# Expert biases split in the routing loop, and a one-item-per-partition table of extra items, in a transformer layer on one core

**Profile.** The page is one execution under the profiler, slowest core; times in us unless marked ns, Lnnn a source line. Parts: engine busy times, 40 slices in busy tenths (PEclk is TensorE's granted clock), DMA queues, the critical chain, the costliest instruction groups (busy, mean ns, idle before and its releaser), DMA issues. The chain is left out here.

```text
span 2607.6 us, 40117 instructions
## 1 busy us (share of the span) xinstructions
PE 2313.7 (89%) x12627; PEld 1596.0 (61%) x12694; DVE 1892.5 (73%) x3313; ACT 1398.8 (54%) x1758; POOL 377.4 (14%) x266
## 2 busy tenths in 40 slices
PE   6996888899898963999999999999999999999993
PEld 4665555455455851577666666667677666666662
DVE  3334666677676457789988778889899987778883
ACT  3231444455555111567766556667767665556663
POOL 3110000000001214012211211212121211111210
PEclk9998999899899975999999999999999999999996
DMA  3001000000001541689887877879889877877874
GB/s 133 24 16 39 6 10 0 17 1 1 2 1 68 177 150 53 241 296 354 319 310 277 291 279 282 329 295 339 317 289 353 318 278 255 279 282 291 322 286 158
DMA packets 107745, 504.39 MB, mean 193 GB/s; under 512 B 11363, under 2 KB 19230, under 8 KB 73790
## 3 DMA queue, kind: packets, MB, share of 16 engines
q1 hardware_dynamic: 88766, 449.16, 44.9%
q0 software_dynamic: 16032, 43.92, 7.0%
q10 hardware_dynamic: 2880, 10.49, 1.0%
HBM read 467.22 MB, written 36.31 MB: 193 GB/s over the span
## 5 line engine op out<-in xcount | busy, mean ns | idle before, releaser
L1940 DVE TENSOR_TENSOR e_lo<-raw,e_hi 128x2048 fp32r<-128x2048 f32 x396 | 903.4, 2288 | 215.2 <-ACT e_hi L1861 214.3
L1861 ACT CAST e_hi<-raw 128x2048 fp32r<-128x2048 f32 x396 | 753.7, 1907 | 287.9 <-PE e_pU L1738 136.5
L1731 PE MATMUL e_pU<-e_hi,e_xhi 128*128 128x512 f32 x1056 | 314.8, 420 | 1.6 <-issue 1.6
L1731 PE MATMUL e_pU<-e_hi,e_xlo 128*128 128x512 f32 x1056 | 288.3, 395 | 0.0
L1738 PE MATMUL e_pU<-e_lo,e_xhi 128*128 128x512 f32 x1056 | 287.0, 394 | 0.0
L1731 PEld LDWEIGHTS e_pU<-e_hi,e_xhi 128*128 128x128 f32 x1056 | 186.2, 191 | 115.3 <-issue 66.1
L1731 PEld LDWEIGHTS e_pU<-e_hi,e_xlo 128*128 128x128 f32 x1056 | 201.5, 191 | 45.8
L1738 PEld LDWEIGHTS e_pU<-e_lo,e_xhi 128*128 128x128 f32 x1056 | 199.9, 189 | 44.3
L1656 POOL DMA_INDIRECT acc<-e_y,e_idx x33 | 62.5, 1893 | 932.5 <-ACT e_y L1884 932.5
L847 PE MATMUL n_pS<-n_k,n_q 96*128 96x512 f32 (+3 forms) x384 | 151.6, 501 | 25.3 <-ACT n_q L1162 14.0
L1731 PE MATMUL e_pD<-e_hi,e_hhi 128*128 128x512 f32 x528 | 159.0, 423 | 1.5 <-DVE e_hlo L1946 1.5
(11 more groups left out here) (372 smaller groups left out, 3685.6 us busy)
## 6 DMA issues: line engine op xcount, KB each, us to landing
raw<-in_moe_w SPq DMA_DIRECT2D x396, 1024.0 KB, 7.7
x_t<-in_x SPq DMA_DIRECT2D x8, 512.0 KB, 3.3
raw<-in_w_out SPq DMA_DIRECT2D x8, 512.0 KB, 6.1
r_x<-in_x SPq DMA_DIRECT2D x8, 512.0 KB, 4.6
acc<-r_h ACTq DMA_DIRECT2D x8, 512.0 KB, 5.3
hn<-r_hn ACTq DMA_DIRECT2D x8, 512.0 KB, 4.4
f_h<-acc SPq DMA_DIRECT2D x8, 512.0 KB, 8.0
out<-f_o SPq DMA_DIRECT2D x8, 512.0 KB, 4.1
```

What stands on the lines that cost most here:

```text
L1731: last = T.matmul(bank(out, b), a[:, k, :], hi[sl][:, c0 + 512 * b:c0 + 512 * b + 512], start=first and a is a_hi and (k, c0) == steps[0], ...
L1861: nc.scalar.copy(hi[sl][:], raw[r][:]).then_inc(hi_ready, 1)
L1940: V.tensor_tensor(lo[sl][:], raw[r][:], hi[sl][:].bitcast(F32), ALU.subtract).then_inc(lo_ready, 1)
```

**Timings so far.**

- time, median of 3: 2618.44 us (2617.91 to 2625.34)
- profiled execution: 2609.31 us, span 2607.6 us
- TensorE matmul busy: 2313.7 us, 89%
- VectorE busy: 1892.5 us, 73%
- ScalarE busy: 1398.8 us, 54%
- GpSimd busy: 377.4 us, 14%
- TensorE busy, 890 to 920 us: 29.79 of 30 us
- TensorE busy, 980 to 1010 us: 1.11 of 30 us, granted clock 0.50
- TensorE busy, 1100 to 1130 us: 29.49 of 30 us

**Reference program.**

```python
h = h + jnp.concatenate([o_mla, o_nsa], axis=-1) @ w_out[l]
h = h + moe_ffn(rms_norm(h, ffn_norm[l]), router_w[l], router_b[l], moe_w1[l], moe_b1[l], moe_w2[l], moe_b2[l])
return rms_norm(h, final_norm)

def moe_ffn(h, router_w, router_b, w1, b1, w2, b2):
    logits = (xt @ router_w + router_b).astype(jnp.float32)
    top_val, top_idx = lax.top_k(logits, TOP_K)
    gate = jax.nn.softmax(top_val, axis=-1)
    ...
    def expert_block(args):
        tok, e, g = args
        hcat = xt[tok] @ w1[e] + b1[e]
        a = jnp.minimum(hcat[:, :D_FF], SWIGLU_LIMIT)
        up = jnp.clip(hcat[:, D_FF:], -SWIGLU_LIMIT, SWIGLU_LIMIT)
        glu = a * jax.nn.sigmoid(SWIGLU_ALPHA * a)
        return (((up + 1.0) * glu) @ w2[e] + b2[e]) * g[:, None]
```

**Change tried.** The biases are loaded in eight column slices and split by VectorE, one slice in each turn of the routing loop, into a tile that lives on into the experts; before, GpSimd split all of them at the start of the experts. The zero rows are stored by SyncE at the start of routing instead of by ScalarE at its end. The table of extra items is computed with one item per partition (32 columns for each operation instead of 27 x 32), and a product with a matrix of ones spreads it over the partitions. Around it, VectorE splits unit 0 first and takes item 0's tokens right behind the table; the preparation of items 1 and 2 stands later, and so does the choice of item 1's tokens on TensorE. Hunks that only declare tiles and semaphores are left out.

```diff
...
@@ -1250,6 +1253,20 @@
             sp.dma_start(g_ffn[:], a["ffn_norm"].to_broadcast([P, D])).then_inc(rld, 16)
             sp.dma_start(rb[:], a["router_b"].to_broadcast([P, NE])).then_inc(rld, 16)
+            def load_bias(t):
+                for part in range(3):
+                    r = slice(NE * part, NE * part + NE)
+                    sp.dma_start(bias_f[r, 0:B1C], a["moe_b1"].rearrange("l e c -> (l e) c")[:, t * B1C:(t + 1) * B1C]
+                                 ).then_inc(b_in, 16)
+                    sp.dma_start(bias_f[r, B1C:], a["moe_b2"].rearrange("l e c -> (l e) c")[:, t * B2C:(t + 1) * B2C]
+                                 ).then_inc(b_in, 16)
+
+            load_bias(0)
+            sp.wait_ge(zero, 1)
+            for d in (R["acc"], R["hn"]):
+                for i in range(DUMP // P):
+                    sp.dma_start(d[SEQ + i * P:SEQ + (i + 1) * P, :], zeros).then_inc(z_out, 16)
+
             for t in range(1, NT):
                 if t == 1:
@@ -1258,6 +1275,8 @@
                 sp.dma_start(x_t[:], x_rows[t]).then_inc(x_in, 16)
                 if t <= RAW:
                     W.load_up(sp, t - 1, t - 1)
+                sp.wait_ge(b_split, t)
+                load_bias(t)
         @block.gpsimd
         def _(pool):
@@ -1376,10 +1395,6 @@
                 hold(act, logits_done, t, passed)
             turned_half(NT - 1)
-            act.wait_ge(zero, 1)
-            for d in (R["acc"], R["hn"]):
-                for i in range(DUMP // P):
-                    act.dma_start(d[SEQ + i * P:SEQ + (i + 1) * P, :], zeros).then_inc(z_out, 16)
             act.wait_ge(e_in, NT)
             nc.scalar.activation(lg[:], lg[:], ACT.Exp).then_inc(e_out, 1)
             act.wait_ge(h_out, 16 * NT)
@@ -1434,14 +1449,37 @@
                 S.mark(V.tensor_reduce(took[:, bass.ds(t, 1), :], hot[:].rearrange("p k (a e) -> p a e k", a=1),
                                        AX_X, ALU.add))
+            def bias(t):
+
+                mid, low, every = slice(NE, 2 * NE), slice(2 * NE, 3 * NE), slice(0, BIAS_ROWS)
+                S = Steps(b_own, 5 * t)
+                to = lambda rows: W.bias[rows, bass.ds(t, 1), :]
+                of = lambda rows: bias_f[rows].unsqueeze(1)
+                hold(dve, b_in, 96 * t + 96, passed)
+                S.mark(V.tensor_copy(to(every), of(every)))
+                S.wait(dve)
+                S.mark(V.tensor_tensor(of(every), of(every), to(every), ALU.subtract))
+                hold(dve, S.sem, S.base + S.n, passed)
+                V.tensor_copy(to(mid), of(mid))
+                S.mark(V.tensor_copy(to(low), of(low)))
+                S.wait(dve)
+                S.mark(V.tensor_tensor(of(low), of(low), to(low), ALU.subtract))
+                hold(dve, S.sem, S.base + S.n, passed)
+                S.mark(V.tensor_copy(to(low), of(low)))
+                S.wait(dve)
+                dve.sem_inc(b_split, 1)
+
             TURN = 6
             S = Steps(own)
+            V.memset(zeros, 0.0).then_inc(zero, 1)
+            V.memset(W.bias[BIAS_ROWS:], 0.0)
             for k in range(KT):
                 dve.wait_ge(w_rounded, k + 1)
                 V.tensor_tensor(w_lo[k], w_out.rows[k], w_hi[k].bitcast(F32), ALU.subtract).then_inc(w_split, 1)
             residual(0, True)
             dve.wait_ge(rld, 48)
             norm(0, S, True)
+            bias(0)
             n0 = S.n
             with dve.Fori(1, NT) as t:
                 S = Steps(own, (t - 1) * TURN + n0)
@@ -1449,10 +1487,10 @@
                 residual(t)
                 top(t - 1, S)
                 norm(t, S)
+                bias(t)
             assert S.n == TURN, S.n
             S = Steps(own, (NT - 1) * TURN + n0)
             turned_half(NT - 1)
-            V.memset(zeros, 0.0).then_inc(zero, 1)
             top(NT - 1, S)
             S.wait(dve)
             V.tensor_copy(took_b[:], took[:]).then_inc(took_r, 1)
@@ -1524,6 +1562,14 @@
         self.cnt, self.cum = M.sb("cnt", [P, NE]), M.sb("cum", [P, NE])
         self.loaded = [M.sem(f"raw_in{r}") for r in range(RAW)]
+        self.bias = M.sb("bias", [P, NT, B1C + B2C], BF16)
+
+    def bias_up(self, c0, n):
+        return self.bias[:, c0 // B1C:(c0 + n - 1) // B1C + 1, 0:B1C]
+
+    def bias_down(self, c0, n):
+        return self.bias[:, c0 // B2C:(c0 + n - 1) // B2C + 1, B1C:]
+
     def load_up(self, sp, r, k, e=0):
         w1 = self.a["moe_w1"].rearrange("l e (k p) c -> k (l e) p c", p=P)
         sp.dma_start(self.raw[r][:], w1[k, bass.ds(e, 1)].rearrange("a p c -> (a p) c")).then_inc(self.loaded[r], 16)
...
@@ -1550,8 +1596,8 @@
         told = M.sb("e_told", [P, 2, 6])
         tmp = M.sb("e_tmp", [P, 3, 2])
         dump, group, over = M.sb("e_dump", [P, 2]), M.sb("e_group", [P, 1]), M.sb("e_over", [P, GROUPS])
-        extra = M.sb("e_extra", [P, 3, EXTRA])
-        is_e, sums = M.sb("e_ise", [P, EXTRA, NE]), M.sb("e_sums", [P, EXTRA, NE])
+        extra, found = M.sb("e_extra", [P, 3]), M.sb("e_found", [P, 3, EXTRA])
+        is_e, sums, first = M.sb("e_ise", [P, NE]), M.sb("e_sums", [P, NE]), M.sb("e_first", [P, 1])
         rows, gates = M.sb("e_rows", [P, MAX_ITEMS, 2]), M.sb("e_gates", [P, MAX_ITEMS, 2])
         idx_next, idx = M.sb("e_idxn", [P, 2], I32), M.sb("e_idx", [P, 2], I32)
         gate = M.sb("e_gate", [P, 2])
...
@@ -1612,11 +1658,6 @@
         @block.sync
         def _(sp):
-            for rows_of in range(3):
-                r = slice(NE * rows_of, NE * rows_of + NE)
-                sp.dma_start(bias_f[r, 0:2 * D], W.a["moe_b1"].rearrange("l e c -> (l e) c")).then_inc(b_in, 16)
-                sp.dma_start(bias_f[r, 2 * D:], W.a["moe_b2"].rearrange("l e c -> (l e) c")).then_inc(b_in, 16)
-
             def free(q):
                 sp.wait_ge(lo_ready, q - RAW + 1)
                 sp.wait_ge(tail_done, q - RAW + 1)
@@ -1662,27 +1703,9 @@
                 pool.sem_inc(scattered, 1)
             last = n_items(pool)
-            pool.memset(bias_b[:], 0.0).then_inc(b_split, 1)
-            pool.wait_ge(b_split, 1)
+            pool.memset(ones[:], 1.0).then_inc(one_ready, 1)
+            pool.wait_ge(one_ready, 1)
             gather(0)
-            for b in range(2):
-                pool.wait_ge(gathered[b], 16)
-
-
-            pool.wait_ge(b_in, 16 * 6)
-            mid, low = slice(NE, 2 * NE), slice(2 * NE, 3 * NE)
-            pool.tensor_copy(bias_b[0:BIAS_ROWS], bias_f[:]).then_inc(b_split, 1)
-            pool.wait_ge(b_split, 2)
-            pool.tensor_tensor(bias_f[:], bias_f[:], bias_b[0:BIAS_ROWS], ALU.subtract).then_inc(b_split, 1)
-            pool.wait_ge(b_split, 3)
-            pool.tensor_copy(bias_b[mid], bias_f[mid]).then_inc(b_split, 1)
-            pool.wait_ge(b_split, 4)
-            pool.tensor_copy(bias_b[low], bias_f[low]).then_inc(b_split, 1)
-            pool.wait_ge(b_split, 5)
-            pool.tensor_tensor(bias_f[low], bias_f[low], bias_b[low], ALU.subtract).then_inc(b_split, 1)
-            pool.wait_ge(b_split, 6)
-            pool.tensor_copy(bias_b[low], bias_f[low]).then_inc(bias_ready, 1)
-            pool.wait_ge(bias_ready, 1)
             gather(1)
             with pool.Fori(1, last) as n:
                 gather(n + 1)
@@ -1761,7 +1784,9 @@
                     q, sl = (p, p % SPLIT) if start else (number(n, p), p % SPLIT)
                     if p == 0:
                         pe.wait_ge(emptied, 2 if start else fill_x(n) + 1)
-                        if not start:
+                        if start:
+                            pe.wait_ge(table_ready, 1)
+                        else:
                             pe.wait_ge(up_read, n)
                     products(q, sl, pU, 4, (x_hi, x_lo), [(p, 0)], p == 0, UP if p == 0 and not rest else 0)
                     between(p)
@@ -1777,16 +1802,12 @@
                         pe.wait_ge(hi_ready, q + 2)
                         rest_up(p + 1, (p + 1) % RAW if start else slot(p + 1))
                 pe.wait_ge(sel_ready, 1 if start else n + 1)
-                if start:
-                    pe.wait_ge(bias_ready, 1)
                 for b in range(4):
-                    last = T.matmul(bank(pU, b), sel_u[:], bank(bias_b, b), start=False, stop=True)
+                    last = T.matmul(bank(pU, b), sel_u[:], W.bias_up(512 * b, 512), start=False, stop=True)
                 if rest:
                     for j in range(GROUPS):
-                        c = slice(QUARTER * j, QUARTER * j + QUARTER)
-                        last = T.matmul(pR[REST * j:REST * j + REST], sel_u[:, 0:REST],
-                                        bias_b[:, 0:2 * D].rearrange("p (two c) -> p two c", two=2)[:, :, c],
-                                        start=False, stop=True)
+                        both = W.bias[:, j:j + NT // 2 + 1:NT // 2, 0:B1C]
+                        last = T.matmul(pR[REST * j:REST * j + REST], sel_u[:, 0:REST], both, start=False, stop=True)
                 last.then_inc(up_done, 1)
```

(104 more changed lines are left out.)

**Forecast.** The prediction took TensorE's ordered work as the bound in both stages: 2618.4 us, less 33 at the start of the experts, plus 23 in the routing loop, gives 2608 us, range 2593 to 2617.

**After the run.** The edit hardly moved the run time (-0.38%).

The changed kernel takes 2608.42 us (median of 5, 2604.2 to 2610.42) against 2619.04 us beside it: a ratio of 0.9962, 95% interval 0.9944 to 0.998, so it is faster by 0.38%. From item 0's up projection to the end of the span this trace of before took 1545.8 us and that of after 1553.1; the traces of the four experiments took 1551 to 1555. Single later items differ by up to 3 us either way (the fifth item took 43.2 us at a granted clock of 0.92 in after, 40.6 at 1.00 in before), and I leave those out.

What follows compares the result with a forecast made beforehand.

Steps and rivals of the forecast that it cites:

- The gain: Start of the experts: VectorE follows x_hi at once, so the first product starts at 993.2 instead of 1026.42, some 33 us earlier.
- the later splits would not eat the gain: Experts: later splits are made during the products, faster than TensorE uses them, so the 33 us gain stays.
- The loss: Routing loop: router starts about 3.5 us late; 21 us for six turns with a weight load, 2 us for first and last.
- the wait for the bias loads: Routing loop: bias loads queue behind a 1 MB weight load ending at 888.2, so the biases come at about 888.9.
- 2.6 scaled from the norm: Routing loop: six small bias operations on VectorE take about 2.6 us, scaled from 1.28 us for 1024 columns.
- the case without a queue: Routing loop: biases not waiting behind weights start at 884.96, hindered by GpSimd, costing about 1 us per turn, 7 in all; 2592.
- The rival: Routing loop: biases land so late that seven turns lose 6 us or more each, 42 against 33, about 2628; slower: chance 0.05.

**Why the prediction came out at the measured time, and which of its steps failed.**

**The main cause of the measured outcome** is a gain of 30 us at the start of the experts, where VectorE takes the first item's tokens far earlier, less a loss of 22 us in the routing loop, where the bias operations delay the copy that TensorE's router product needs and its clock falls behind that wait. The trace has 53.17 us before and 22.75 us after from the start of the experts' stage to the first product, and 97.39 us before and 119.22 us after for seven turns of routing. The last tile adds 1.1 us to the loss, and from the first product to the reading of item 0's up projection 0.6 us of the gain are lost again, so that item 0 ended 6.9 us earlier. The measured time went from 2619.04 to 2608.42 us, 10.6 less (5 to 15 by the interval of the ratio), and 2608 was predicted. The 3.7 us between 6.9 and 10.6 are not located; over six kernels the time from there to the end varies from 1546 to 1555 us in the traces. With the bias operations moved behind that copy the kernel took 2583.09 us and seven turns took 97.37 us, as before the change: the loss in the routing loop is one of position alone.

**The gain: right in kind, 3 us too large.** The prediction took 33 us, on the ground that VectorE would at once follow ScalarE's rounding of the first item's tokens (x_hi) and that the first product would come 4.23 us later. VectorE does follow (x_hi at 1012.94, VectorE at 1013.05), but the transposes that feed x_hi began 15.0 us into the stage instead of 14.0, and TensorE stood 2.83 us ahead of its first product instead of 1.17. No run shows what the 2.83 us are. That the later splits would not eat the gain held: it was 30.4 us at the first product and 29.9 at the end of item 0's up projection.

**Where the gain comes from.** Both parts of the change reach the same delay, so they don't add up. With the bias part alone the end of item 0's up projection came 67.1 us after the start of the stage, with order and table alone also 67.1, before 88.6, with both 58.7: 21.4 us each, 29.9 together. Without GpSimd's bias work VectorE's table and one-hot operations lost their stretching (4.97 to 0.21 us, 10.53 to 2.19); with the new order they stood ahead of it or behind the first product, and the splits were stretched instead (14.96 us for three, against 6.68). The Trainium skill, SBUF — State Buffer, "Who interferes with whom", says that VectorE and GpSimd contend only for a shared pair of ports, and that the one that gets it first holds it for its whole instruction while the other is blocked. The trace of before agrees: a VectorE operation that takes 0.21 us undisturbed took 4.97 us and ended 0.08 us after GpSimd's one of 5.98 us.

**The loss: right in size, wrong in mechanism.** The prediction took 21 us for six turns with a weight load, as the bias slices would land behind the 1 MB load of weights and the router would start 3.5 us late, and 2 us for the others: 23 in all. The step that failed is the wait for the bias loads: it was nothing. The slices are loaded a turn ahead (issued at 895.46 us, used in the turn after), the bias operations never waited for them, and they began at 891.33, right behind the norm. In its place stood two costs, each from the same late copy:

- TensorE's wait. The bias operations took 4.04 us where GpSimd's staging ran beside them, instead of the 2.6 scaled from the norm; that scaling is itself low, as six operations of 384 columns at 1.28 us for 1024 make 2.9, and the last slice, with GpSimd idle beside it, took 3.0. In one turn the router product started 10.84 us after VectorE's second residual sum instead of 9.20, and over seven turns 10.4 us later in sum. Here the prediction's 7 us for the case without a queue was too small.
- TensorE's clock. In five of the seven turns the granted clock fell to 0.50 (1.2 GHz) behind that wait and stayed there for 3 to 7 us of full work. This is the rest, 21.8 - 10.4 = 11.4 us, and the prediction had no term for it.

With two operations fewer per slice the wait was 0.4 us instead of 1.5, the clock stayed at 1.00, and seven turns took 101.02 us instead of 119.22: of 18.2 us saved only 7.3 are the operations themselves (the router product started that much earlier, summed over the turns), the other 10.9 are the clock. So the errors of the loss, a queue that was not there against longer bias operations and a clock that was left out, happened to be of one size (23 us predicted, 22.95 in the trace at the start of the experts), and the time was met by that. It is luck, and so is the rest of the agreement: the gain was 3 us too large, and the 3.7 us that are not located made up for it.

**The rival** for a slower kernel, slices that land so late that each turn loses 6 us, was built on the same queue, for which the bias operations never waited. What could have made it slower is the clock: the longest turns, with 18.7 and 18.8 us against 14.0, lost nearly 5 us each. The kernel with the bias part alone, which has that loss and a smaller gain, took 2621.48 us.

What stays open is when such a wait makes the clock fall. In the changed kernel waits of 1.3 to 1.5 us were followed by a fall in five turns, and one of 1.62 us was not; in the kernel with the bias part alone the same turn waited 1.61 us and the clock did fall, so the length of the wait alone does not decide. The waits of about 0.4 us were never followed by one. Whether the narrow table or the order gives the larger share of their part was not tried.

**What to carry to other kernels.**

Work that fits into an engine's idle time is free only in the gap itself: the same bias operations cost 22 us of the routing loop in front of the copy that TensorE needed and nothing behind it, so look up which wait they stand ahead of. Before pricing a transfer by what is queued ahead of it, follow in the code for which turn it is loaded. Where a busy TensorE gets a new wait in every turn, price the clock as well: here it doubled the cost.

**What the runs showed of the hardware.**

One wait of 1.3 to 1.5 us per turn, in a stream that kept TensorE at 29.8 of 30 us busy before, was followed in five of seven turns by a fall of the granted clock from 1.00 to 0.50. The fall came 0.9 to 2.4 us after work had resumed; in one turn it held from 898 to over 904 us. It cost 1.6 to 3.2 us per turn on top of the wait. I had expected the cost of a short wait to be the wait. With waits of 0.4 us the clock stayed at 1.00.

GpSimd's own operations become longer too when VectorE is dense: with the new order and the narrow table alone, one of its casts took 4.69 us beside VectorE's splits instead of 2.82, its last subtraction 7.99 instead of 5.99, and three splits of VectorE 14.96 instead of 6.68.
